# Row tiles of two normalisations turned by transposing DMAs instead of TensorE

### What does this kernel compute?

```python
h = rmsnorm(x, norm_mix)
z = h @ w_in                       # q, k, v, gates, convolution inputs
hm = mlstm_chunkwise(...)          # 16 chunks of 128 tokens in this kernel
x = x + concat(hm, conv) @ w_out
hf = relu(rmsnorm(x, norm_mlp) @ w_up)          # normalisation 1, 1024 -> 4096
x = x + (hf * hf) @ w_down
gate = sigmoid(rmsnorm(x, norm_ple) @ w_ple_gate)   # normalisation 2
x = x + gate * (p @ w_ple_proj)
y = rmsnorm(x, norm_final)
```

### What does the change do?

`turned` no longer issues products: TensorE only waits, ahead of the first matmul that reads the tiles, until their DMAs have landed. `moved` no longer copies from PSUM: ScalarE waits for the normalised tile and issues one transposing DMA from `xn` to `hT`, with one of four semaphores in turn. VectorE's wait ahead of writing `xn` is now for the landing of the DMA of tile t - 2. ScalarE's order shifts a little.

```diff
-            def turned(j, t):
-                b = bank('all', ACT, 'tr', j, t)
-                pe.wait_ge(*DVE.at('xn', j, t))
-                for kc in range(8):
-                    inst = pe.transpose(out=Pb(b)[:, kc * 128:(kc + 1) * 128], in_=xn[t % 2][:, kc * 128:(kc + 1) * 128], identity=identb)
-                inst.then_inc(*PE.up('tr', j, t))
+            def turned(j, ts):
+                for t in ts:
+                    pe.wait_ge(*k['tr%d' % (t % 4)].at('t', j, t))
...
                     if fb == 0 and fc == 0:
-                        pe.wait_ge(*(ACT.at('hR', 1, rows(tb)[-1]) if tb < 4 else DVE.at('h', 1, 4, 7)))
+                        if tb < 4:
+                            turned(1, rows(tb))
+                        else:
+                            pe.wait_ge(*DVE.at('h', 1, 4, 7))
...
-                if t >= 2:
-                    turned(1, t - 2)
             up(0, 0)
-            turned(1, 13)
-            turned(1, 14)
...
-                pe.wait_ge(*ACT.at('hR', 2, t))
+                turned(2, [t])
...
                     down_rows([6, 7], s)
-                    if s >= 1:
-                        turned(2, s - 1)
...
-                if s == NR:
-                    turned(2, s - 1)
...
             def moved(j, t):
-                act.wait_ge(*PE.at('tr', j, t))
-                act.activation(out=hT[:, :, tok(t)], in_=Pb(banks.of('tr', j, t)).rearrange("p (k t) -> p k t", k=8),
-                               func=AF.Copy).then_inc(*ACT.up('out', 'tr', j, t))
-                ACT.table['act', ('hR', j, t)] = ACT.n
+                n = 'tr%d' % (t % 4)
+                if (j, t) >= (1, 4):
+                    act.wait_ge(*k[n].now())
+                act.wait_ge(*DVE.at('xn', j, t))
+                act.dma_start(out=hT[:, :, tok(t)], in_=xn[t % 2], transpose=True).then_inc(*k[n].up('t', j, t))
...
             for t in range(NR):
-                if t >= 2:
-                    moved(1, t - 2)
                 square_rows(1, t)
                 rs_rows(t)
+                if t >= 1:
+                    moved(1, t - 1)
             act.wait_ge(*k['out_p'].at('p'))
             relu(0, 0)
-            moved(1, 13)
             moved(1, 14)
...
             for s in range(NR):
+                if s >= 1:
+                    moved(2, s - 1)
                 if s >= 3:
                     square_rows(3, s - 3)
-                if s >= 1:
-                    moved(2, s - 1)
                 square_rows(2, s)
...
+            moved(2, 14)
             gate(512, 'gr', 13, 0)
-            moved(2, 14)
             gate(512, 'gr', 13, 1)
...
                 if t >= 2:
-                    dve.wait_ge(*PE.at('tr', j, t - 2))
+                    dve.wait_ge(*k['tr%d' % ((t - 2) % 4)].at('t', j, t - 2))
                 elif j == 2:
-                    dve.wait_ge(*PE.at('tr', 1, 14))
+                    dve.wait_ge(*k['tr%d' % ((14 - t) % 4)].at('t', 1, 14 - t))
```

More of the change, by code:

```diff
@@ L346, in counters @@
                       + ['gb%d' % j for j in (1, 2, 3)] + ['cst', 'wg', 'wq0', 'wq1', 'wk0', 'wk1', 'wv', 'wog', 'gscr', 'dscr', 'dbc0', 'dbc1', 'smp', 'scopy', 'out_m', 'out_s',
-                         'out_p', 'out_cv', 'wo0', 'wo1', 'wu0', 'wu1', 'wd0', 'wd1', 'sC0', 'sC1', 'sU0', 'sU1', 'sCo0', 'sCo1', 'wgp', 'wpp', 'pT']):
+                         'out_p', 'out_cv', 'wo0', 'wo1', 'wu0', 'wu1', 'wd0', 'wd1', 'sC0', 'sC1', 'sU0', 'sU1', 'sCo0', 'sCo1', 'wgp', 'wpp', 'pT'] + ['tr%d' % t for t in range(4)]):
                 k[n] = Count(n, tab, 16)
```

### What does the profiler show before the change?

One profiled execution on the slowest core, in us unless ns is written; L12 is line 12 of the kernel. 1 busy time (PEld: TensorE's weight loads), 2 busy tenths in 40 slices (PEclk: granted clock), 3 DMA queues, 4 the chain that ended last, 5 costly groups with the idle time before them and its releaser, 6 DMA issues.

```text
span 877.3 us, 16168 instructions; the slowest of 8 cores (871.5 to 877.3 us)
## 1 busy us (share of the span) xinstructions
PE 827.7 (94%) x5014; PEld 438.7 (50%) x5091; DVE 554.2 (63%) x959; ACT 342.1 (39%) x787; POOL 211.1 (24%) x266
## 2 busy tenths in 40 slices
PE   3699999899999999999999999999999999999994
PEld 1245555555554555555545445454454645455442
DVE  3564355777678688757566656666565635666675
ACT  2463466465545664331212111121211134555644
POOL 1000446465631112110202002010000000365554
PEclk9689999999999999999999999999999999999998
DMA  7960617455748612312512516115056052011112
GB/s 178 248 149 8 129 49 157 86 146 98 178 102 166 138 49 77 93 49 50 96 49 47 110 38 137 56 31 114 25 109 109 1 97 49 25 73 50 71 78 96
DMA packets 19155, 79.15 MB, mean 90 GB/s; under 512 B 2802, under 2 KB 3570, under 8 KB 14978
## 3 DMA queue, kind: packets, MB, share of 16 engines
q0 software_dynamic: 4608, 29.91, 20.2%
q1 hardware_dynamic: 14466, 48.21, 18.2%
HBM read 94.97 MB, written 13.08 MB: 123 GB/s over the span
## 4 chain that ended last, share of the span: by engine, by line
PE 80%; DVE 7%; issue 4%; ACT 4%; DMA 3%; POOL 2%; DVEq 0%; POOLq 0%; ACTq 0%; SPq 0%
PE psum L364 75%; DMA arena<-xT 2%; PE psum L585 1%; PE psum L406 1%; DMA arena<-w_in 1%; DVE arena L1209 1%; PE psum L378 1%; ACT arena L842 1%; DVE arena L1197 1%; DVE psum L1099 1%; DVE arena L1100 1%; DVE arena L1095 1%; ACT arena L907 0%; DVE arena L1024 0%; DVE psum L1096 0%
## 5 line engine op out<-in xcount | busy, mean ns | idle before, releaser
L364 PE MATMUL psum<-arena 128*128 128x512 bf16 (+5 forms) x4278 | 773.1, 337 | 13.0 <-DVE arena L1100 4.2
L364 PEld LDWEIGHTS psum<-arena 128*128 128x128 bf16 x4354 | 386.3, 98 | 367.9 <-issue 18.6
L932 ACT ACTIVATE arena<-psum 128x512 f32<-128x512 f32 (+2 forms) x160 | 81.7, 515 | 292.8 <-PE psum L364 266.7
L1197 DVE TENSOR_TENSOR arena<-arena,psum 128x512 f32<-128x512 f32 x240 | 159.8, 685 | 37.5 <-PE psum L364 36.2
L1234 DVE TENSOR_TENSOR arena<-arena,psum 128x512 bf16<-128x512 f32 (+2 forms) x160 | 92.0, 583 | 125.7 <-ACT arena L932 123.7
L1470 POOL DMA_DIRECT2D arena<-w_down x8 | 4.3, 537 | 282.1 <-DVE arena L1189 152.9
L907 ACT ACTIVATE arena<-arena 128x1024 bf16<-128x1024 f32 x44 | 46.3, 1052 | 39.1 <-POOL arena L1538 29.4
L1538 POOL TENSOR_TENSOR arena<-arena 128x512 f32<-128x512 f32 (+1 forms) x36 | 44.8, 1267 | 14.3 <-DVE arena L1307 14.3
L1209 DVE SCALAR_TENSOR_TENSOR arena<-arena 128x1024 bf16<-128x1024 f32 x30 | 40.9, 1363 | 7.1 <-POOL arena L1489 4.7
L918 ACT ACTIVATE arena<-psum 128x1024 bf16<-128x1024 bf16 x30 | 30.4, 1018 | 23.4 <-PE psum L585 23.4
L1024 DVE SCALAR_TENSOR_TENSOR arena<-arena 128x512 bf16<-128x512 f32 (+3 forms) x64 | 31.9, 569 | 7.4 <-ACT arena L714 7.4
(11 more groups left out here) (204 smaller groups left out, 610.0 us busy)
## 6 DMA issues: line engine op xcount, KB each, us to landing
arena<-w_up POOLq DMA_DIRECT2D x8, 1024.0 KB, 13.1
arena<-w_down POOLq DMA_DIRECT2D x8, 1024.0 KB, 11.0
arena<-sC SPq DMA_DIRECT2D x16, 512.0 KB, 3.6
yT<-arena SPq DMA_DIRECT2D x14, 512.0 KB, 2.6
arena<-xT SPq DMA_DIRECT2D x6, 1024.0 KB, 9.8
arena<-xR SPq DMA_DIRECT2D x3, 2048.0 KB, 11.8
arena<-gscr SPq DMA_DIRECT2D x16, 256.0 KB, 4.5
sCo<-arena SPq DMA_DIRECT2D x8, 512.0 KB, 2.7
```

The source lines that it names most:

```text
L364: inst = pe.matmul(out, l, r, start=(i == 0), stop=(i == len(pairs) - 1))
L932: act.activation(out=rtmp[i % 2][:, 0:n], in_=Pf(banks.of('up', fb, fc, tb))[:, 0:n], func=AF.Relu).then_inc(*ACT.up('relu', i))
L1197: dve.tensor_tensor(out=xr(t)[:, hs], in0=xr(t)[:, hs], in1=Pf(banks.of(*key, t, half)), op=ALU.add).then_inc(*DVE.up('out', *key, t, half))
```

### How long did it take before?

| | |
|---|---|
| time, median of 3 (lowest, highest) | 876.48 us (876.23, 876.67) |
| profiled execution: its own time, span of the slowest core | 878.86 us, 877.3 us |
| busy PE / VectorE / ScalarE / GpSimd | 94% / 63% / 39% / 24% |
| share of the chain of waits: PE, VectorE, ScalarE, DMA | 80%, 7%, 4%, 3% |
| identity products (L585): count, busy | 240, 18.3 us |
| ScalarE's copies of them (L918): count, busy | 30, 30.4 us |
| 1024 KB weight loads `w_up` (GpSimd queue), issue to landing | 13.1 us |
| 512 KB state loads `sC` (SyncE queue), issue to landing | 3.6 us |

### What happened to the run time?

Run time went up by 1.3%.

The changed kernel takes 887.38 us (median of 4 runs, 887.21 to 888.43) against 876.36 us before on the same chip: a ratio of 1.013, 95% interval 1.0113 to 1.0148. It is slower by 11 us. In some executions the cores of one die are granted a lower clock and the kernel takes some per cent longer; such runs are left out of every median here.

The account below looks back on a forecast made before the run. TensorE was taken to bound the kernel where the change acts: 13.5 us of products, 1.0 of copy, perhaps 2 of waits, about 16, so 860 us; some 3 us given back made it 862, 8 chances in 10 between 852 and 890.

Parts of the forecast that it names:

- TensorE bounds the first stage: First stage: one row tile takes 3.90 us on TensorE, of which its set of eight identity products is 0.45 us.
- The new wait: VectorE may write a normalised tile only when the transpose of two tiles before has landed; about 5 us for issue and landing.
- The strongest way to the other side: First stage: transposes take 9 us beside state and weight loads, period 5.5 us, kernel about 892 us; slower overall 0.30.
- a landing of 6 us for every tile: First stage: a transposing DMA landing in 6 us gives back some 3 us, counted as likely.
- the 16 us to be gained: Both stages, if the DMAs keep up: 13.5 us of products, 1.0 of last copy, perhaps 2 of waits, so 860 us.
- the gain of about 8 us, called safe: Last stage: sets stand 9.46 us apart, the period leaves over 15 us for the DMA, so about 8 us seems safe.
- the copy's 1.0 us: Very end of the kernel: ScalarE's copy of the last tile, 1.03 us on the chain, counted as gained.

### Why the prediction of 862 us was wrong

**What was right.** TensorE bounds the first stage before: eight identity products took 0.45 us of each 3.90 us tile. With all turning left out the first stage shrank from 58.8 to 53.4 us, close to the 5.9 us of its 13 sets. The new wait, VectorE for the landing of the transpose two tiles back, was named, and is the wait that lost the time. The kernel's 887.4 us lay inside the range of 852 to 890, but by the range's width: the forecast was a gain of 14 us and the result a loss of 11.

**The main cause.** The prediction took one landing time for all tiles and guessed 6 us. The typical one was 3.1 us, half of that. But the first two transposes of the first stage, issued at 277 and 287 us, landed after 21.1 and 12.5 us, because 4 MB of weight and state loads issued from 267 to 275 us were still in flight. Their issue held ScalarE for 7.7 and 10.2 us where it is 1.23 us in the median. VectorE stood 16.9 us for the buffer, TensorE filled its eight banks and stood 6.9 us, and then ran about 5 us at a granted clock of 0.50. At the stage's end it stood 8.6 us again, for a VectorE that was late and had waited 4.3 us for one more transpose. The first stage took 70.7 us where it had taken 58.8. With three of those loads cut to an eighth of their bytes, and issued within 5 us of their old time, the first stage took 57.5 us and the kernel 875.88 us, ratio 0.9994 (0.9981 to 1.0006) to the kernel before: the loss had gone. With the transposing DMAs in the last stage only, the kernel took 878.46 us, so about 9 of the 11 us are the first stage's. That run also excludes a cost of first use of this size: its very first transpose took 1.33 us to issue and 3.1 us to land (at most 2.4 and 3.9 us on any core).

On shared engines the Trainium skill, "DMA: Bandwidth & Descriptors", section "Rules for kernel authors", says that DMAs spread over SyncE, ScalarE and GpSimd all run on the same 16 engines and interleave. The trace agrees: a transpose of ScalarE's queue took 21.1 us beside loads of the two other queues and 3.0 us alone.

**The step that failed: a landing of 6 us for every tile, which gives back some 3 us of the first stage.** It gave all tiles one landing. Measured were 21.1 and 12.5 us for the first two and 3.1 us for the typical one, and against a kernel with nothing in place of the products (53.4 us) the first stage lost not 3 but 17.3 us: 13.2 us went with the three weight loads (70.7 to 57.5), the other 4.1 us stayed. The price was in the profile of the kernel before. Its DMA share was 0.96 to 0.99 from 280 to 300 us, and 0.20 and less from 300 to 330, and its state loads, 3.6 us in the median of the whole span, landed as follows when issued in that stretch (DMA issues, 262 to 300 us):

```profile
arena<-sC SPq DMA_DIRECT2D x2, 512.0 KB, 20.5
```

The strongest way to the other side spoke of loads, but as a landing of 9 us and a period of 5.5 us over all 15 tiles (892 us), and it was held less likely. In fact two tiles were hit hard and a third, beside a 512 KB state load at 336 us, took 8.0 us. That the time came near 892 us is luck: the mechanism was not a period.

**The term that was mis-sized: the 16 us to be gained.** The prediction added up 30 sets of products at 0.45 us (13.5 us), 1.0 us for the last copy and some 2 us of waits. But only 26 of the 30 sets stand on the chain of waits of the kernel before, and that chain leaves TensorE ahead of some of these: from 330.8 to 337.2 us and from 752.8 to 761.4 us it runs through VectorE, ScalarE and GpSimd, where an earlier TensorE would only wait longer. With nothing in place of products and copies the kernel gained about 10 us (866.61 against 876.64), not 16. In the last stage the gain of about 8 us, called safe, was at most 2.3 us: leaving the products out took the stage from 144.0 to 141.7 us, as TensorE's waits rose from 4.1 to 6.0 us and the granted clock was 0.50 for some 3 us behind the longest of them. The transposing DMAs did not reach even that: 145.3 us, with 9.7 us of waits of TensorE. The last tile shows it at its plainest. Chain of the changed kernel, then of the kernel before at the same place (start us, length us, what):

```profile
865.41 2.01 DVE arena L1201
...
867.48 3.08 DMA arena<-arena
...
870.80 3.19 PE psum L364 x8
```

```profile
860.81 0.46 PE psum L585 x8
861.35 1.03 ACT arena L918
...
862.63 1.90 PE psum L364 x8
```

Products and copy were 1.5 us of the chain, the transpose is 3.1 us, and the eight matmuls behind it take 3.19 us in place of 1.90, as TensorE had stood idle and was granted 0.50 for the first 2.6 us. The prediction had taken the copy's 1.0 us off this place and put nothing in.

**What stays open.** That ScalarE's wait ahead of its squares holds the last stage was tried and refuted: with the issue of each transpose put behind the squares the ratio was 1.0125 against 1.013, and TensorE's waits were 9.5 us against 9.7. Which of VectorE's, GpSimd's and ScalarE's steps sets the last stage's pace was not isolated. Nor was the cause of the 4.1 us that the first stage keeps with the loads cut; there VectorE waited 4.8 to 6.8 us for ScalarE, which now issues the transposes, against 1.0 to 2.4 us before. Why a busy queue holds the issue itself is open, and so is how much of the first issue's 5.0 us with the cut loads comes from the state loads. There was no kernel with TensorE's products and the same cut loads to compare with, so the ratio of 0.9994 may flatter the transposes; the first stage's 57.5 us does not hang on that. Simply holding two loads back to 334 us is no remedy: it cost the kernel before 6.4 us too, and moved the collision to the stage's last tile (15.5 us).

### What carries over to other kernels?

Price a DMA that stands in a short buffer ring by the traffic in flight at the moment it is issued, stage by stage, not by its median; the DMA share in windows, and what other DMAs of that stretch took to land, show that traffic before anything is built. An issue onto busy queues can hold the issuing engine too, so look at what else that engine feeds. And a term taken off the busiest engine counts in full only up to that engine's next wait: leave the work out in one run to learn what can be won, before replacing it.

### What did the runs show of the hardware?

A transposing DMA of a 128x1024 bf16 tile within the core's memory held ScalarE for 1.23 to 1.25 us and landed 3.0 to 3.1 us after its issue began when nothing else ran; it showed as 1056 packets of about 250 bytes. The time on the issuing engine was not constant: 7.7 and 10.2 us beside 4 MB of loads, 3.8 to 6.3 us over the cores for the first one with three of the loads cut.

DMA view of the kernel with transposes in the last stage only, core 2, 726 to 737 us: GB/s in 40 slices of 0.275 us, the single transpose near the right end.

```profile
GB/s 0 179 149 194 268 357 432 343 283 209 238 149 194 209 223 194 89 60 30 15 15 15 0 0 60 0 0 0 0 0 0 16 210 215 209 209 95 0 0 0
```

While it ran alone it moved 209 to 215 GB/s, for about as long as its issue took. The Trainium skill, "Advanced Engine Details and Errata", section "X-Bar Transpose (TRN2)", expects 350 to 400 GB/s per core; for single transposes of this size the trace shows 210, and that is what to reckon with here.

TensorE, after standing 6.9 us in the first stage, was granted 0.50 for about 5 us of work; after 2.1 us of standing behind two short matmuls at the end, 0.50 for 2.6 us. A stall that another engine causes is thus paid again behind it.
